# Slots counted by split units, another order of raw units, and a ring of eleven half units for the experts' weights

## The chip, the cores and the metric

The kernel runs on one NeuronCore of a Trainium2 chip. The metric is the device time of one execution in microseconds (us), and lower is better.

## The reference

Two layers of a hybrid backbone act on 256 latent tokens and 256 context tokens of 1024 channels, all in float32. Cut to what matters here:

```python
mod = s_lat @ w_ada[layer] + b_ada[layer]          # six shifts, scales, gates of 1024; context has its own
u = modulate(rmsnorm(h, norm1_g[layer]), sh1, sc1)
... # short gated conv on the first columns of w_in, mLSTM on q, k, v, gates, o
h = h + g1 * (jnp.concatenate([y_conv, y_mlstm], axis=-1) @ w_out[layer])
u2 = modulate(rmsnorm(h, norm2_g[layer]), sh2, sc2)
# layer 0: swiglu(u2, ffn_w1, ffn_w3, ffn_w2) with d_ff 2816, for latent and context tokens
# layer 1: top-2-of-8 experts of d_ff 2816, for the 256 latent tokens
h = h + g2 * channel_mixer(...)
return rmsnorm(h, final_norm_g)
```

## The kernel before

All weights lie in DRAM as a stream of units of 128 x 2048 floats (1.05 MB). SyncE (SP) loads each unit in two halves of 128 x 1024 (512 KB) into one of three tiles `raw[n % 3]`, n being the unit's position in the stream. Each float32 product is made of three TensorE (PE) matmuls at full rate: ScalarE (ACT) rounds a half unit to `whi` (L632), VectorE (DVE) makes `wlo = raw - whi` (L913), and `mm3` multiplies high by high, high by low and low by high (L1455 to L1457). `whi` and `wlo` have three slots each, also chosen by `n % 3`. SP may load the half at position n once DVE has finished with that of n - 3 (semaphore `lo_ready`), ACT may round into a slot once PE has finished the unit that held it (`unit_used`, counted by `holder(n)`), and PE waits for `lo_ready` in `arrived`.

Every engine runs a program of its own in a fixed order; ACT and DVE call `split_to(n)`, which splits all units up to position n, at places written out by hand. So a split can stand behind another wait of the same engine.

The stages are: the first modulation columns (`rows`, `turn_rows`, L1513, L1524: one row of the weights times the condition, turned into columns); the conv projection `conv0` in six units (`columns`), between them the modulation units of `ADA_LATER` (PE turns a row with `turn_rows`, DVE stores it in `modulation`, L973, and that frees the bank); the mLSTM; the output projection; the FFN in 34 units n = 0 to 33; layer 1 likewise; the routing; and the experts, a loop of 8 experts of 33 units. In the FFN some positions hold raw units: modulation weights that are not split but weighed by DVE directly (`weigh`, L932 and L934) into `acc`, and added up on PE by `sum_chunk` (L1535) after FFN unit `SUM_AFTER`. `RAW_AFTER` says behind which FFN unit each of them stands. The first half of a chunk's weighing waits until PE has summed the chunk two before it (`chunk_earlier`), as they share `acc`.

`columns(units, ...)` takes one or two units; of two it waits for both and then goes through the eight channel blocks kt, taking both units in each. The DMA program for the experts is `load_rest`, a loop over the three slots.

Of the kernel before, what the change touches and what calls it, by code (L numbers as in the profile page):

```python
# [13 lines left out]
P = 128  # L14
D = 1024
KT = D // P
# [28 lines left out]
RAW_AFTER.update({2 * i + 2 if i < 12 else 13 + i: (*ADA_LAT[i // 2], i % 2) for i in range(16)})  # L45
# [51 lines left out]
assert (N_UNITS + 2) % SLOTS == 0 and NE * UPE % SLOTS == 0  # L97
# [47 lines left out]
STATIC = UNIT_AT["moe"] + 2  # L145
assert STATIC % SLOTS == 0
# [176 lines left out]
def backbone(nc, stream, tokens, params, out):  # L323
# [5 lines left out]
    with ctx:  # L329
# [9 lines left out]
        h = sb("h", [P, KT, NT])  # L339
        u_hi = sb("u_hi", [P, KT, NT], f32r)  # L340
# [97 lines left out]
        raw_loaded = [[sem(f"raw_loaded{i}_{half}") for half in range(2)] for i in range(SLOTS)]  # L438
        hi_ready, lo_ready, unit_used = sem("hi_ready"), sem("lo_ready"), sem("unit_used")
# [71 lines left out]

        def bank_of(name):
            return bank[FILLS.at[name][0]]
# [52 lines left out]
        def unit_loops(kind, extra=None):  # L566
            n = UNIT_LOOP[kind]
            out = {unit_used: n, hi_ready: 2 * n, lo_ready: 2 * n,
                   **{s: 16 * n // SLOTS for halves in raw_loaded for s in halves}}
            out.update(extra or {})  # L570
            return out
# [5 lines left out]
        def _(sp):  # L577
# [6 lines left out]
            for n in range(SLOTS, STATIC):  # L584
                for half, c in enumerate(HALVES):
                    sp.wait_ge(lo_ready, 2 * (n - SLOTS) + half + 1)
                    sp.dma_start(raw[n % SLOTS][:, c], stream[STREAM[n][0], :, c]
                                 ).then_inc(raw_loaded[n % SLOTS][half], 16)

            def load_rest(first, turns, back):  # L590

                with sp.Fori(0, turns) as i:
                    for j in range(SLOTS):
                        slot = (first + j) % SLOTS
                        for half, c in enumerate(HALVES):
                            sp.wait_ge(lo_ready, i * (2 * SLOTS) + (2 * (first + j - SLOTS) + half + 1))
                            sp.dma_start(raw[slot][:, c],
                                         stream[ds(i * SLOTS + (first + j - back), 1), :, c]
                                         .rearrange("a p n -> p (a n)")).then_inc(raw_loaded[slot][half], 16)


            load_rest(STATIC, (N_UNITS + 2 - STATIC) // SLOTS, 0)
            sp.wait_ge(npass_ready, 1)
            passes = sp.value_load(npass[0:1, 0:1], min_val=1, max_val=2)
            with sp.If(passes > 1):

                load_rest(N_UNITS + 2, NE * UPE // SLOTS, NE * UPE)
# [10 lines left out]
        def _(act):  # L618
# [6 lines left out]
            def split(n):  # L625
# [3 lines left out]
                for half, c in enumerate(HALVES):  # L629
                    loaded = raw_loaded[n % SLOTS][half]  # L630
                    act.wait_ge(loaded, t.at(loaded, 16 * (n // SLOTS + 1)))
                    nc.scalar.activation(whi[n % SLOTS][:, c], raw[n % SLOTS][:, c], ACT.Copy).then_inc(hi_ready, 1)  # L632
# [268 lines left out]
        def _(dve):  # L901
# [7 lines left out]
            def split(n):  # L909

                for i, c in enumerate(HALVES):
                    dve.wait_ge(hi_ready, t.at(hi_ready, 2 * ORDINAL[n] + 1 + i))
                    TTn(wlo[n % SLOTS][:, c], raw[n % SLOTS][:, c], whi[n % SLOTS][:, c].bitcast(f32),  # L913
# [145 lines left out]
            for l in range(DEPTH):  # L1059
# [5 lines left out]
                for c in range(6):  # L1065
                    split_to(POS[f"conv{l}", c] + 2)
                    if c < CT:
                        dve.wait_ge(*t.full(f"conv {l} {c} 0"))
                        if l == 0 and c in ADA_LATER:
                            split_to(POS[f"conv{l}", c] + 3)  # L1070
# [22 lines left out]
                    if l == 0:  # L1093
                        for cc in ADA_LATER.get(c - 1, []):
# [355 lines left out]
        def _(pe):  # L1450
# [8 lines left out]
            def arrived(n, half=1):  # L1459

                pe.wait_ge(lo_ready, t.at(lo_ready, 2 * n + half + 1))
                return n % SLOTS
# [86 lines left out]
            def columns(units, width, kts, names, hi, lo, before=None, last_kt=KT - 1, js=(0, 1)):  # L1549
# [4 lines left out]
                for i, u in enumerate(units):  # L1554
                    sl = arrived(u)
                    for j in js:
                        if 0 in kts:
                            pe.wait_ge(*t.free(names[i][j]))
                for kt in kts:
                    if before:  # L1560
# [567 lines left out]
```

## Time and profile before

| | |
|---|---|
| median of 3 runs | 1819.35 us (1815.72 to 1820.04) |
| the profiled execution's own time | 1819.76 us |
| its span, first to last instruction | 1817.8 us |
| mean granted TensorE clock | 0.967 |
| busy PE, DVE, ACT | 1711.6, 1338.7, 973.3 us |
| read from HBM | 405.49 MB, 224 GB/s over the span |
| conv0 of layer 0 | 58.5 to about 170 us |
| FFN of layer 0 | 362 to 756 us |
| experts | 980 to 1802 us |

Columns are explained where they occur below. The idle time in brackets behind an instruction is what its engine waited before it, and what ended the wait. A busy PE is counted until the modelled end of a matmul, about 0.4 us after its start, though the next one starts 0.23 us after it; so a short wait on PE costs more or less than its idle figure, and is best read from the starts.

### The profile page before, as it was taken

To read this page: it belongs to the slowest core of one execution; us is meant where nothing else is said; L and a number is where in the kernel's file an instruction comes from. 1 tells how busy PE (TensorE), PEld (TensorE's weight loads), DVE (VectorE), ACT (ScalarE), POOL (GpSimd) and SP (SyncE) were. 2 spreads that over 40 slices of the span, in tenths; PEclk is the share of its full clock that TensorE was granted. 3 is DMA by queue.
4 is the path that set the end of the run, shared out by engine and by line. 5 is a ranking of instruction groups with operands and counts; after the bars stand their busy time and mean duration, and the time that the engine had idled before them with its cause. 6 is when DMAs were issued, how large, how long until landed. Compare 5 with 4: busy or idle time off the path is not lost.

```text
span 1817.8 us, 25506 instructions
## 1 busy us (share of the span) xinstructions
PE 1711.6 (94%) x8420; PEld 1400.9 (77%) x8420; DVE 1338.7 (74%) x1832; ACT 973.3 (54%) x1240; POOL 40.8 (2%) x35
## 2 busy tenths in 40 slices
PE   5789998899999999899888999999999999999997
PEld 2566887778888887788777787888878787877876
DVE  6665557486766644567465988898888898889887
ACT  6334236332222212342354777777777787777775
POOL 0000000200000000200110000000000000000000
PEclk7899999999999999899987999999999999999998
DMA  7365221246455544253132999999899999999995
GB/s 291 119 207 186 70 71 37 80 148 220 154 195 177 171 139 141 92 163 98 42 116 83 359 340 334 348 320 361 304 361 317 347 350 324 361 310 360 318 345 207
DMA packets 111229, 407.41 MB, mean 224 GB/s; under 512 B 12352, under 2 KB 12352, under 8 KB 111040
## 3 DMA queue, kind: packets, MB, share of 16 engines
q1 hardware_dynamic: 111168, 406.59, 64.1%
q8 instruction: 40, 0.66, 0.1%
q14 instruction: 21, 0.17, 0.0%
HBM read 405.49 MB, written 1.05 MB: 224 GB/s over the span
## 4 chain that ended last, share of the span: by engine, by line
PE 55%; DMA 16%; DVE 13%; issue 7%; ACT 6%; DVEq 1%; ACTq 0%; POOL 0%; SPq 0%; POOLq 0%
PE bank L1455 16%; DMA raw<-stream 16%; PE bank L1457 16%; PE bank L1456 16%; DVE wlo L913 8%; ACT whi L632 4%; PE bank L1868 2%; DVE h L1383 1%; PE bank L1535 1%; PE bank L1599 1%; PE bank L1513 1%; PE bank L1733 1%; PE bank L1484 1%; DVE hid L1420 0%; PE bank L1524 0%
## 5 line engine op out<-in xcount | busy, mean ns | idle before, releaser
L632 ACT ACTIVATE whi<-raw 128x1024 fp32r<-128x1024 f32 x712 | 735.7, 1057 | 464.0 <-PE bank L1457 267.6
L913 DVE TENSOR_TENSOR wlo<-raw,whi 128x1024 fp32r<-128x1024 f32 x712 | 847.2, 1222 | 146.0 <-ACT whi L632 131.3
L1455 PE MATMUL bank<-whi,xe_hi 128*128 128x512 f32 (+1 forms) x768 | 294.2, 383 | 6.4 <-DVE wlo L913 5.7
L1457 PE MATMUL bank<-whi,xe_lo 128*128 128x512 f32 (+1 forms) x768 | 287.3, 374 | 0.0
L1456 PE MATMUL bank<-wlo,xe_hi 128*128 128x512 f32 (+1 forms) x768 | 286.8, 373 | 0.0
L1455 PE MATMUL bank<-u_hi,whi 128*128 128x512 f32 (+1 forms) x672 | 253.2, 377 | 32.5 <-DVE wlo L913 12.6
L1456 PE MATMUL bank<-u_lo,whi 128*128 128x512 f32 (+1 forms) x672 | 250.1, 372 | 0.0
L1457 PE MATMUL bank<-u_hi,wlo 128*128 128x512 f32 (+1 forms) x672 | 249.8, 372 | 0.0
L1455 PEld LDWEIGHTS bank<-whi,xe_hi 128*128 128x128 f32 x768 | 144.3, 188 | 44.6 <-DVE wlo L913 20.1
L1455 PEld LDWEIGHTS bank<-u_hi,whi 128*128 128x128 f32 x672 | 131.1, 195 | 56.8 <-DVE wlo L913 19.6
L1457 PEld LDWEIGHTS bank<-whi,xe_lo 128*128 128x128 f32 x768 | 144.3, 188 | 27.1
L1456 PEld LDWEIGHTS bank<-wlo,xe_hi 128*128 128x128 f32 x768 | 144.6, 188 | 23.9
L1457 PEld LDWEIGHTS bank<-u_hi,wlo 128*128 128x128 f32 x672 | 130.8, 195 | 21.2
L1456 PEld LDWEIGHTS bank<-u_lo,whi 128*128 128x128 f32 x672 | 131.3, 195 | 20.3
L1455 PE MATMUL bank<-whi,hT_hi 128*128 128x512 f32 x352 | 142.2, 404 | 1.6 <-DVE wlo L913 1.1
L1457 PE MATMUL bank<-whi,hT_lo 128*128 128x512 f32 x352 | 138.6, 394 | 0.0
L1456 PE MATMUL bank<-wlo,hT_hi 128*128 128x512 f32 x352 | 138.2, 393 | 0.0
L934 DVE SCALAR_TENSOR_TENSOR acc<-raw,condf,acc 128x512 f32<-128x512 f32 x140 | 101.4, 749 | 3.1
L1455 PE MATMUL bank<-whi,u_hi 128*128 128x512 f32 x224 | 92.2, 412 | 2.7 <-DVE v L1201 1.9
L1457 PE MATMUL bank<-whi,u_lo 128*128 128x512 f32 x224 | 88.9, 397 | 0.0
L1456 PE MATMUL bank<-wlo,u_hi 128*128 128x512 f32 x224 | 88.7, 396 | 0.0
L1455 PEld LDWEIGHTS bank<-whi,hT_hi 128*128 128x128 f32 x352 | 66.5, 189 | 23.5 <-DVE wlo L913 10.3
(238 smaller groups left out, 1895.4 us busy)
## 6 DMA issues: line engine op xcount, KB each, us to landing
raw<-stream SPq DMA_DIRECT2D x768, 512.0 KB, 5.8
h<-tokens SPq DMA_DIRECT2D x1, 2048.0 KB, 14.1
out<-result SPq DMA_DIRECT2D x2, 512.0 KB, 2.6
par<-params SPq DMA_DIRECT2D x1, 721.5 KB, 4.2
```

What stands on the lines that cost most here:

```text
L632: nc.scalar.activation(whi[n % SLOTS][:, c], raw[n % SLOTS][:, c], ACT.Copy).then_inc(hi_ready, 1)
L913: TTn(wlo[n % SLOTS][:, c], raw[n % SLOTS][:, c], whi[n % SLOTS][:, c].bitcast(f32), ALU.subtract).then_inc(lo_ready, 1)
L934: last = STT(dst, src, by, dst, ALU.mult, ALU.add)
L1383: last = STT(h[:, kt, 0:SEQ], ps[:, 256 * j:256 * j + 256], mod_col(1, 5, kt, 0), h[:, kt, 0:SEQ], ALU.mult, ALU.add)
L1455: mm(dst, a_hi, b_hi, start=start, stop=False)
L1456: mm(dst, a_hi, b_lo, start=False, stop=False)
L1457: return mm(dst, a_lo, b_hi, start=False, stop=stop)
L1484: ins = mm(bank_of(f"norm {tag}")[:, tt:tt + 1], src[:, tt * P:tt * P + P], ones[:, 0:1], start=first and tt == 0, stop=kt == KT - 1 and t ...
L1513: last = mm(ps[0:4, :], cond4[:, kt, :], w[sl][:, kk * 512:kk * 512 + 512], start=kt == 0 and w is whi, stop=kt == KT - 1 and w is wlo)
L1535: last = mm(ps[:, 2 * j + s:2 * j + s + 1], acc[:, tile, j * P:j * P + P], ones[:, 0:1], start=True, stop=True)
L1599: last = nc.tensor.transpose(ps[:, hd * P:hd * P + P], src[:, a, hd:hd + 1].broadcast_to([P, P]), ident)
L1868: last = mm(ps[:, j * P:j * P + P], src[:, tt, kt * P:kt * P + P], pick[:, tt, ds(e, 1), :].rearrange("p a s -> p (a s)") if not isinstanc ...
```

## The change

Five things change. `whi` and `wlo` slots go by a unit's number among the split ones, `slot_of_split`, no longer by its position, so that a raw unit takes no slot of them; `holder` follows. The last four raw units stand behind FFN units 25, 27, 29 and 30 (before 25 to 28). In conv0 DVE does `modulation` of the chunk before as soon as the conv unit's bank is full, ahead of the next split and of the conv arithmetic. `columns(..., apart=True)` in the first pair of conv0 and of the FFN takes the steps in the order of kt + 2.5 i, i being the unit, and waits for the second unit only at its first step. And the experts' raw halves lie in a ring of eleven: six in the three `raw` tiles and five in `raw_more`, where `u_hi` and `u_lo` were, loaded from the point at which PE has turned the last of these ("utok 7").

```diff
-RAW_AFTER.update({2 * i + 2 if i < 12 else 13 + i: (*ADA_LAT[i // 2], i % 2) for i in range(16)})
+RAW_AFTER.update({f: (*ADA_LAT[i // 2], i % 2) for i, f in enumerate((*range(2, 26, 2), 25, 27, 29, 30))})
...
+RING = 11
+assert 2 * UPE % RING == 0 and NE * UPE % RING == 0
...
 def holder(pos):
 
-    q = pos - SLOTS
-    while q >= 0 and not STREAM[q][1]:
-        q -= SLOTS
-    return ORDINAL[q] + 1 if q >= 0 else 0
+    return max(0, ORDINAL[pos] - SLOTS + 1)
+
+
+def slot_of_split(pos):
+
+    return ORDINAL[pos] % SLOTS
...
+            raw_more = tensors(stack)("raw_more", [P, RING - 2 * SLOTS, UNIT // 2])
...
+        def raw_half(n, half):
+
+
+            if n < MOE:
+                return raw[n % SLOTS][:, HALVES[half]], raw_loaded[n % SLOTS][half], 16 * (n // SLOTS + 1)
+            m = 2 * (n - MOE) + half
+            r = m % RING
+            if r < 2 * SLOTS:
+                where = raw[(MOE + r // 2) % SLOTS][:, HALVES[r % 2]]
+            else:
+                where = raw_more[:, r - 2 * SLOTS, :]
+            return where, ring_loaded[r], 16 * (m // RING + 1)
...
+            sp.wait_ge(*Counts(sp).full("utok 7"))
+            for m in range(2 * SLOTS, 26):
+                n, half = MOE + m // 2, m % 2
+                if m >= RING:
+                    sp.wait_ge(lo_ready, 2 * MOE + m - RING + 1)
+                where, loaded, _ = raw_half(n, half)
+                sp.dma_start(where, stream[n, :, HALVES[half]]).then_inc(loaded, 16)
+
+            def load_rest(m0, turns, unit):
 
                 with sp.Fori(0, turns) as i:
...
+                    for j in range(2 * RING):
+                        where, loaded, _ = raw_half(MOE + (m0 + j) // 2, j % 2)
+                        sp.wait_ge(lo_ready, i * (2 * RING) + (2 * MOE + m0 + j - RING + 1))
...
                     split_to(POS[f"conv{l}", c] + 2)
                     if c < CT:
                         dve.wait_ge(*t.full(f"conv {l} {c} 0"))
-                        if l == 0 and c in ADA_LATER:
-                            split_to(POS[f"conv{l}", c] + 3)
+                        if l == 0:
+                            for cc in ADA_LATER.get(c - 1, []):
+                                modulation(0, cc, f"turn {cc}")
+                            if c in ADA_LATER:
+                                split_to(POS[f"conv{l}", c] + 3)
...
-                        for cc in ADA_LATER.get(c - 1, []):
+                        for cc in ADA_LATER.get(c - 1, []) if c >= CT else []:
                             modulation(0, cc, f"turn {cc}")
...
+                steps = [(kt, i) for kt in kts for i in range(len(units))]
+                if apart:
+                    steps = sorted(steps, key=lambda s: s[0] + 2.5 * s[1])
+                begun, seen = set(), set()
+                for kt, i in steps:
+                    u = units[i]
+                    if i not in begun:
+                        begun.add(i)
+                        arrived(u)
...
-                columns(u[0:2], W, range(KT), names[0:2], u_hi, u_lo, u_part)
+                columns(u[0:2], W, range(KT), names[0:2], u_hi, u_lo, u_part, apart=l == 0)
...
-                            columns([at, POS["ffn", 1]], NT, range(KT), names, u_hi, u_lo, u_ready)
+                            columns([at, POS["ffn", 1]], NT, range(KT), names, u_hi, u_lo, u_ready,
+                                    apart=True)
```

DVE around conv units 2 and 3, before; `mod<-bank` is `modulation`, `wlo<-raw,whi` a split, `t` and `conv` the conv arithmetic of the unit:

```order
L1083 SCALAR_TENSOR_TENSOR conv<-t,par,conv 128x4x63
L1083 SCALAR_TENSOR_TENSOR conv<-t,par,conv 128x255
L973 TENSOR_TENSOR mod<-bank,par 128x8
L913 TENSOR_TENSOR wlo<-raw,whi 128x1024 x2
L965 COPY ada_row_later<-bank 4x512
L913 TENSOR_TENSOR wlo<-raw,whi 128x1024 x4
L1073 TENSOR_TENSOR t<-bank,diag 128x512
```

The same place of the changed kernel, from the end of the arithmetic of unit 2 to that of unit 3:

```order
L1109 SCALAR_TENSOR_TENSOR conv<-t,par,conv 128x255
L936 TENSOR_TENSOR wlo<-raw,whi 128x1024 x2
L988 COPY ada_row_later<-bank 4x512
L936 TENSOR_TENSOR wlo<-raw,whi 128x1024 x2
L996 TENSOR_TENSOR mod<-bank,par 128x8
L936 TENSOR_TENSOR wlo<-raw,whi 128x1024 x2
L1099 TENSOR_TENSOR t<-bank,diag 128x512
```

`modulation` has moved from behind the conv arithmetic of its unit to ahead of the last split that precedes it.

DVE around FFN unit 26, before; `acc<-raw` is a raw unit being weighed, and the row of L932 is the first of chunk (1, 11), which waits for the sum of chunk (1, 9):

```order
L913 TENSOR_TENSOR wlo<-raw,whi 128x1024 x2
L1309 TENSOR_TENSOR hid<-bank,sil 128x512 x2
L1313 TENSOR_TENSOR hid_lo<-hid,hid_hi 128x512 x2
L932 TENSOR_SCALAR acc<-raw,condf 128x512
L934 SCALAR_TENSOR_TENSOR acc<-raw,condf,acc 128x512 x3
L913 TENSOR_TENSOR wlo<-raw,whi 128x1024 x2
L973 TENSOR_TENSOR mod<-bank,par 128x8
L977 SCALAR_TENSOR_TENSOR gain<-mod,par 128x8
```

The same place of the changed kernel; the weighing ahead of the split is now the second half of chunk (1, 10), which waits for no sum:

```order
L1335 TENSOR_TENSOR hid<-bank,sil 128x512 x2
L1339 TENSOR_TENSOR hid_lo<-hid,hid_hi 128x512 x2
L957 SCALAR_TENSOR_TENSOR acc<-raw,condf,acc 128x512 x4
L936 TENSOR_TENSOR wlo<-raw,whi 128x1024 x2
L996 TENSOR_TENSOR mod<-bank,par 128x8
L1000 SCALAR_TENSOR_TENSOR gain<-mod,par 128x8
L936 TENSOR_TENSOR wlo<-raw,whi 128x1024 x2
L996 TENSOR_TENSOR mod<-bank,par 128x4
```

The row with the wait for a sum has moved to behind the store of `mod` and `gain`.

## Rows read from the trace of the kernel before

**Rows 1.** Timeline of PE: start, us, instruction, idle time before it and its releaser

```profile
58.53 0.76 PE L1455 MATMUL bank<-u_hi,whi 128*128 128x512 f32 x1 [4.86 <-DVE wlo L913]
...
85.74 0.40 PE L1513 MATMUL bank<-whi,cond 128*4 128x512 f32 x1 [1.88 <-DVE wlo L913]
...
89.14 0.50 PE L1455 MATMUL bank<-u_hi,whi 128*128 128x512 f32 x1 [1.18 <-DVE wlo L913]
...
107.66 0.47 PE L1455 MATMUL bank<-u_hi,whi 128*128 128x512 f32 x1 [2.58 <-DVE mod L973]
...
387.98 0.50 PE L1455 MATMUL bank<-u_hi,whi 128*128 128x512 f32 x1 [2.25 <-DVE wlo L913]
...
686.04 0.77 PE L1455 MATMUL bank<-u_hi,whi 128*128 128x512 f32 x1 [5.50 <-DVE mod L973]
```

**Rows 2.** Waits of the whole span: us in total, times, longest

```profile
PE bank L1455 <- DVE mod L973: 10.7, 3, 5.5
```

**Rows 3.** Experts by stretch: us, busy us (x) of PE, PEld, DVE, ACT, POOL, clock, DMA share, GB/s

```profile
1002.20:1070.23 68.03, 67.00 (x324) 54.90 (x323) 60.55 (x56) 52.26 (x56) 0.00 (x0) 1.00 0.99 362
1070.23:1173.18 102.95, 101.57 (x490) 82.54 (x490) 90.56 (x92) 78.69 (x85) 0.00 (x0) 1.00 0.94 335
...
1377.92:1478.83 100.91, 99.85 (x484) 82.01 (x485) 90.53 (x91) 78.38 (x84) 0.00 (x0) 1.00 0.95 339
```

**Rows 4.** Waits between 1070.23 and 1787.07 us, seven experts

```profile
ACT whi L632 <- DMA raw<-stream: 128.8, 249, 2.2
...
PEld bank L1455 <- DVE wlo L913: 28.0, 55, 1.1
```

**Rows 5.** Timeline of DVE in the first stages

```profile
48.74 2.35 DVE L913 TENSOR_TENSOR wlo<-raw,whi 128x1024 fp32r<-128x1024 f32 x2
...
55.68 2.35 DVE L913 TENSOR_TENSOR wlo<-raw,whi 128x1024 fp32r<-128x1024 f32 x2
...
84.46 4.63 DVE L913 TENSOR_TENSOR wlo<-raw,whi 128x1024 fp32r<-128x1024 f32 x4
...
102.01 2.36 DVE L913 TENSOR_TENSOR wlo<-raw,whi 128x1024 fp32r<-128x1024 f32 x2 [4.72 <-ACT whi L632]
...
107.35 0.17 DVE L973 TENSOR_TENSOR mod<-bank,par 128x8 f32<-128x8 f32 x1
```

**Rows 6.** Stretches of the first stages and the FFN, columns as in rows 3

```profile
51.40:58.50 7.10, 1.84 (x8) 1.78 (x9) 5.01 (x11) 0.91 (x2) 0.00 (x0) 0.50 0.46 149
58.50:61.60 3.10, 3.07 (x7) 2.47 (x8) 3.00 (x8) 2.75 (x5) 0.00 (x0) 0.50 0.86 267
61.60:81.80 20.20, 20.20 (x90) 16.60 (x89) 5.00 (x10) 2.88 (x7) 0.00 (x0) 1.00 0.19 61
...
126.50:129.90 3.40, 3.40 (x10) 2.63 (x9) 3.40 (x4) 0.00 (x0) 0.00 (x0) 0.50 0.41 120
...
686.00:689.70 3.70, 3.66 (x9) 2.95 (x10) 3.52 (x6) 2.88 (x4) 0.00 (x0) 0.50 0.83 278
```

**Rows 7.** Timelines of ACT and DVE in the FFN

```profile
384.40 3.90 ACT L632 ACTIVATE whi<-raw 128x1024 fp32r<-128x1024 f32 x4 [11.59 <-PE bank L1457]
...
680.58 0.49 DVE L932 TENSOR_SCALAR acc<-raw,condf 128x512 f32<-128x512 f32 x1 [10.78 <-PE bank L1535]
```

**Rows 8.** Groups by line: instructions, count, busy us, mean ns

```profile
L1040 DVE SCALAR_TENSOR_TENSOR u_lo<-scaled,mod,u_hi 128x256 fp32r<-128x256 f32 x56 | 24.8, 479 | 1.8 <-ACT u_hi L671 1.8
```

**Rows 9.** Timeline of PE and of its weight loads (PEld) within an expert

```profile
1097.09 0.39 PE L1457 MATMUL bank<-whi,xe_lo 128*128 128x512 f32 x1
1097.99 0.50 PE L1455 MATMUL bank<-whi,xe_hi 128*128 128x512 f32 x1 [0.50 <-DVE wlo L913]
...
1144.29 0.40 PE L1457 MATMUL bank<-whi,hT_lo 128*128 128x512 f32 x1
...
1144.69 0.19 PEld L1455 LDWEIGHTS bank<-whi,hT_hi 128*128 128x128 f32 x1 [0.43 <-DVE wlo L913]
...
1145.03 0.39 PE L1456 MATMUL bank<-wlo,hT_hi 128*128 128x512 f32 x1
```

More of the change, by code:

```diff
@@ L605, in _ @@
             with sp.If(passes > 1):
[L607 removed]
+                load_rest(2 * NE * UPE + 4, NE * UPE // RING, MOE + 2)
             with sp.Else():
@@ L629, in split @@
                 for half, c in enumerate(HALVES):
-                    loaded = raw_loaded[n % SLOTS][half]
-                    act.wait_ge(loaded, t.at(loaded, 16 * (n // SLOTS + 1)))
-                    nc.scalar.activation(whi[n % SLOTS][:, c], raw[n % SLOTS][:, c], ACT.Copy).then_inc(hi_ready, 1)
+                    src, loaded, count = raw_half(n, half)
+                    act.wait_ge(loaded, t.at(loaded, count))
+                    nc.scalar.activation(whi[slot_of_split(n)][:, c], src, ACT.Copy).then_inc(hi_ready, 1)
             ahead = [0]
@@ L1547, in _, with columns @@
                 turn_rows(i, ADA_FIRST[i])
-            def columns(units, width, kts, names, hi, lo, before=None, last_kt=KT - 1, js=(0, 1)):
-                for i, u in enumerate(units):
-                    sl = arrived(u)
-                    for j in js:
[L1557 to L1560, printed above, removed]
-                        before(kt)
-                    for i, u in enumerate(units):
-                        sl = u % SLOTS
-                        for j in js:
-                            w = slice(kt * 256 + j * P, kt * 256 + j * P + P)
-                            last = mm3(bank_of(names[i][j])[:, 0:width], whi[sl][:, w], wlo[sl][:, w],
-                                       hi[:, kt, 0:width], lo[:, kt, 0:width], kt == 0, kt == last_kt)
-                        if kt == last_kt:
-                            last.then_inc(unit_used, 1)
+            def columns(units, width, kts, names, hi, lo, before=None, last_kt=KT - 1, js=(0, 1), apart=False):
+                steps = [(kt, i) for kt in kts for i in range(len(units))]
[7 more added lines that the diff above has]
+                        arrived(u)
+                        for j in js:
+                            if 0 in kts:
+                                pe.wait_ge(*t.free(names[i][j]))
+                    if before and kt not in seen:
+                        seen.add(kt)
+                        before(kt)
+                    sl = slot_of_split(u)
+                    for j in js:
+                        w = slice(kt * 256 + j * P, kt * 256 + j * P + P)
+                        last = mm3(bank_of(names[i][j])[:, 0:width], whi[sl][:, w], wlo[sl][:, w],
+                                   hi[:, kt, 0:width], lo[:, kt, 0:width], kt == 0, kt == last_kt)
+                    if kt == last_kt:
+                        last.then_inc(unit_used, 1)
             for l in range(DEPTH):
```

31 lines of the change are left out of this document (13 added, 18 removed).

## The prediction

> **What bounds the kernel now.** I read the waits first, then the timeline of PE for each wait, then stretches of the stages. PE is the engine the others work for, so what counts is where PE stands still. The reader is to see three kinds of standing still.
>
> In conv0 of layer 0, PE waits 4.86 us before its first matmul, 1.88 and 1.18 us behind the first pair of units, and 2.58 us ahead of unit 3; the same wait stands once more, 18.5 us later, ahead of unit 4 [rows 1]. The last kind is named by its releaser: `mod` L973, the store of a modulation chunk, which keeps a bank. All its waits together are 10.7 us in three [rows 2], so the third is one of 5.5 us: that at 686.04, in the FFN [rows 1]. The FFN has one more, 2.25 us at 387.98, where a split is late [rows 1].
>
> Four times the clock stands at 1.2 GHz (0.50) just around or behind such a wait [rows 6]: from 51.40 to 61.60, 126.50 to 129.90, 686.00 to 689.70, and once more for 3.4 us behind the wait at 387.98. In such a stretch PE issues 10 matmuls in 3.40 us where it issues 90 in 20.20 us at 2.4 GHz, 0.224 us each [rows 6].
>
> In the experts PE is busy 101.57 of 102.95 us, but that hides short waits, because a matmul is counted as busy for 0.39 us and the next one starts after 0.23. What shows them is the weight load: 28.0 us in 55 waits for `wlo`, over seven experts, while ACT waits 128.8 us in 249 waits for a half unit to land [rows 4]. There DMA works at a share of 0.94 with 335 GB/s; that it can do more shows in 1002 to 1070, 362 GB/s at a share of 0.99 [rows 3].
>
> **The change part by part.** A: the first pair of conv0. The second unit's split ends at 55.68 + 2.35 = 58.03, the first's at 48.74 + 2.35 = 51.09 [rows 5], and PE's rows and turn of a chunk end at about 53.7 (4.86 before 58.53 [rows 1]). In the new order PE has 18 matmuls of the first unit (three kt of six) before it needs the second. The clock is at 0.50 then. It rose 3.1 us after the matmuls had begun (58.50 to 61.60) [rows 6]; if it rises as late after an earlier beginning or somewhat later, by about 58.2, PE does 10 of the 18 at 0.45 us each till 58.2, the other 8 by 60.0, and the remaining 78 of the 96 at 0.224 by 77.5. Before, the 96 began at 58.53, lost 1.5 us to the half clock, and ended at 58.53 + 21.5 + 1.6 = 81.6. Gain 4.1. Bounds: 2.3 if the clock stays at 0.50 up to 61.60; 4.9 is the whole wait.
>
> B: what follows the pair. Its first unit now ends three steps of six matmuls (4.1 us) ahead of the pair, before one step (1.4 us). DVE's chain hangs on that: conv arithmetic, then the two splits at 84.46 to 89.09 [rows 5], which PE waited for (1.88 + 1.18 = 3.1 us). 2.7 us earlier, the first split is on time. The second needs the slot of the pair's second unit, so ACT can round it only after the pair's end: copy 0.6, rounding 2.0, split, done about 4.7 us behind the end, where PE has 3.9 us of rows to do. So 0.8 us remain: gain 2.3. Bounds 0 to 3.1.
>
> C: the two waits for `mod` in conv0. The split that stands ahead of it ends at 102.01 + 2.36 = 104.37, the store at 107.52, and PE starts at 107.66 [rows 1, 5]. With the store moved ahead (0.17 us; it needs PE's turn, which comes straight behind the unit), PE's start hangs on the split. Both splits end before PE is through its rows, 2.58 us ahead of its start. Gain 2 x 2.58 = 5.2; the store may push the split by 0.2, and the arithmetic now done later is needed by nobody at once. Bounds 4 to 5.5. Behind the second of the two stands a stretch at half clock: 10 matmuls in 3.40 us against 15 [rows 6], 1.2 us by count, 1.7 by clock. I take 1.5 (0 to 1.7).
>
> D: the wait at 387.98. ACT rounds FFN unit 2 only at 384.40, 11.59 us after it became idle, released by PE [rows 7]: by position its slot was that of FFN unit 0, as a raw unit stands between. Counted by split units it is that of the last out unit, long free. ACT can round it in those 11.59 us, and DVE, which idles ahead of it, too. Gain 2.3 (2.25 [rows 1]; bounds 2 and 2.4), and 1.4 of the stretch at 0.50 behind it (0 to 1.7).
>
> E: the wait at 686.04. DVE stood 10.78 us for PE's sum (L1535) before it could weigh the first half of chunk (1, 11), and the split and the store of `mod` that PE's next unit needed stood behind that [rows 7]. In the new order a half that waits for no sum stands there, so `mod` is stored some 10 us earlier, under the unit that PE is then in. Gain 5.5, and of the stretch behind it, 9 matmuls in 3.70 us against 16.5 [rows 6], 1.7. Bounds 4.5 to 7.3. The chunk sums move to 29 and 32; PE does as many as before, and the bank each takes is next used two units or more later, 20 us for a store of 0.2. The slot counting costs nothing elsewhere: DVE and ACT split FFN units one unit ahead, under 10.7 us of matmuls each.
>
> The `apart` order in the FFN I cost at 0. There u_lo for one kt takes DVE four instructions of 0.48 us [rows 8], 1.9 us, and six matmuls 1.4, so PE could wait 0.5 us a step in the first three: up to 1.5 us. What hides it is that PE begins at half clock, as in conv0 (2.7 us for six). With that cover gone it costs 1.5.
>
> F: the experts. In the example in rows 9 the load's idle time of 0.43 costs PE (0.40 - 0.23) + (0.34 - 0.23) = 0.28 us by the starts, 65%. So the 28.0 us cost 18.2. One wait in each expert is no load's: that at 1097.99 costs 0.90 - 0.23 + 0.11 = 0.78 [rows 9], and stands behind DVE's addition of the expert's output to `h`; 7 x 0.78 = 5.5. That leaves 12.7 for seven experts, 1.8 each. A second way: the seven stretches have a mean of (1787.07 - 1070.23) / 7 = 102.4 us, the fastest, with the same work, 100.91 [rows 3, 4]; 1.5 x 8 = 12. I take 12.5 for all eight. The ring lets loads run 11 half units ahead of DVE, not 6: 11 x 1.53 = 17 us. An expert is 33 x 1.049 = 34.6 MB; at 362 GB/s 95.6 us, under the 101 that PE then needs, so DMA can keep up. The nine loads that now wait for "utok 7" (about 961, against 936 for four of them before) have till 984 to land: nine at 1.45 us are 13. Bounds: 5, if half of the waits have their cause in DVE's own order; 19, if small waits at the gather go as well.
>
> The Trainium skill ("DMA: Bandwidth & Descriptors", Where 436 GB/s comes from) gives about 358 GB/s as a core's share of HBM. The ceiling in rows 3 is 362, so the trace agrees; by either number DMA would be no bound at 343 GB/s.
>
> Sum: 4.1 + 2.3 + 5.2 + 1.5 + 2.3 + 1.4 + 5.5 + 1.7 + 12.5 = 36.5. The profiled execution took 1819.8, 0.4 above the median of the runs. 1819.8 - 36.5 = 1783.3, and by the median 1782.9: I say 1783.
>
> **The rivals.** 1. The ring brings little: ACT's waits for loads are only the form in which DVE's own fullness shows. For it: DVE is busy 90.56 of 102.95 us, and a just-in-time chain ends in a wait anyway. Against: the fastest expert has the same DVE time. F is then 2, the time 1793.5.
>
> 2. The early gains are given back: the clock keeps its low stretches, and in conv0 DVE's order makes the next split late. A is 2.3, B 0, the three stretches 0: 24 - 8.7, with F as forecast 1792.
>
> 3. The pace of matmuls itself quickens once nothing waits. In conv0 at a DMA share of 0.19 it is 0.224 us, in the experts 0.23 [rows 6, 9], so at most 0.006 x 372 = 2.2 us an expert: 1783 - 18 = 1765. Against: the bytes per expert stay the same. The Trainium skill ("TensorE: Matmul & The Clock Gate", Part 1) has 215.7 ns for back-to-back matmuls of 512 columns; by that the experts would fall to DMA's 95.6 us, 6.8 less each, 54 in all, and the time to about 1741; no row here comes near that pace.
>
> 4. Slower: DVE becomes the bound. 30 of 66 half units are then read from `raw_more`, at another place in memory. If splits from there take longer than 1.22 us, DVE passes PE's 101 us at 0.33 us more each (91 + 10), uses up F at 0.38, and the whole gain at (105.4 - 91) / 30 = 0.48 more. At 0.6 more an expert is 109 us: +53 - 24, 1848. Nothing in the trace speaks for it: splits from all three `raw` tiles take the same time.
>
> 5. The change doesn't do what it says, since other waits stand ready right behind each: within 0.3%, 1819.
>
> **How the numbers follow.** Chances: forecast 0.74, rival 1 0.11, rival 2 0.07, rival 3 0.03, rival 4 0.03, rival 5 0.02. The forecast's own range, from the bounds of F and A mostly, is 1775 to 1793; to reach rivals 1 and 2 with their spread it goes to 1798, and I leave the rest out. A measurement of this kernel can tell about 0.3% (5.5 us) from no change. Faster holds the forecast, rivals 1 to 3: 0.95, less 0.01 for several misses together: 0.94. Same 0.03, slower 0.03.
>
> **What would show it.** A: PE's first matmul of conv0 near 53.8, a wait for `wlo` near 60 at most. C and E: no row of PE waiting for `mod`. D: ACT rounding FFN unit 2 near 373 minus what was gained before. The FFN then shows clock 1.00 throughout behind its start. F: an expert in about 100.9 us, ACT's waits for loads near nothing, and those for PE in their place; DMA share 0.94 or more at 343 GB/s. Wrong would make it: landings still just in time with eleven in flight, splits from `raw_more` that take longer, or DVE standing ahead of PE in conv0 at another instruction.

## The result, and the profile after

The changed kernel takes 1770.73 us (median of four runs, 1769.62 to 1771.89). The kernel before took 1817.59 us on the same chip (1815.72 to 1820.04). The ratio is 0.973, with a 95% interval from 0.9705 to 0.9756: 46.9 us less, where 36.5 were forecast. 1771 lies below the whole range, 1775 to 1798. The two profiled executions have spans of 1817.8 and 1770.0 us, 47.8 apart, and these are compared here.

PE's timeline of the changed kernel, at the rows that answer to [rows 1] (start, us, instruction, idle time before it and its releaser). The mapping is: 58.53 before is now 53.49, 89.14 is 82.00, 107.66 is 97.81, 387.98 is 371.36, and 686.04 is 662.00.

```profile
53.49 0.80 PE L1481 MATMUL bank<-u_hi,whi 128*128 128x512 f32 x1
...
82.00 0.50 PE L1481 MATMUL bank<-u_hi,whi 128*128 128x512 f32 x1 [0.73 <-DVE wlo L936]
...
97.81 0.39 PE L1481 MATMUL bank<-u_hi,whi 128*128 128x512 f32 x1
...
371.36 0.39 PE L1481 MATMUL bank<-u_hi,whi 128*128 128x512 f32 x1
...
662.00 0.48 PE L1481 MATMUL bank<-u_hi,whi 128*128 128x512 f32 x1
```

Of the seven waits of [rows 1] (that of 2.58 us counts twice) one is left, 0.73 us at 82.00; the rows behind the first pair, once 1.88 us late, follow it at once. No row of PE waits for `mod` any more. The lead, by how much earlier the same matmul now starts, grows from mark to mark: 5.0 us, 7.1, 9.9, 16.6, 24.0.

DVE's timeline in conv0 shows why. Its columns are the same. The store of `mod` now comes before the two splits at 94.90, and waits only for PE's turn.

```profile
87.81 2.34 DVE L936 TENSOR_TENSOR wlo<-raw,whi 128x1024 fp32r<-128x1024 f32 x2
94.30 0.17 DVE L996 TENSOR_TENSOR mod<-bank,par 128x8 f32<-128x8 f32 x1 [4.15 <-PE bank L1550]
94.90 2.36 DVE L936 TENSOR_TENSOR wlo<-raw,whi 128x1024 fp32r<-128x1024 f32 x2 [0.43 <-ACT whi L655]
```

Stretches of the changed kernel, with the columns of [rows 3]: the start of conv0 and the rest of its first pair, the FFN's first pair, the first expert, and two of the seven others.

```profile
51.20:58.00 6.80, 6.27 (x19) 5.33 (x20) 4.71 (x10) 0.91 (x2) 0.00 (x0) 0.51 0.49 161
58.00:77.20 19.20, 19.20 (x87) 15.88 (x85) 10.83 (x23) 7.01 (x11) 0.00 (x0) 1.00 0.32 109
347.77:371.36 23.59, 23.59 (x96) 19.36 (x97) 22.44 (x42) 11.20 (x18) 0.00 (x0) 0.92 0.28 85
939.34:1041.23 101.89, 101.89 (x485) 87.33 (x486) 81.51 (x84) 71.62 (x79) 0.00 (x0) 0.92 0.86 319
1041.23:1140.94 99.71, 99.20 (x493) 83.15 (x491) 89.94 (x92) 76.49 (x84) 0.00 (x0) 1.00 0.94 348
1340.35:1440.07 99.72, 99.20 (x493) 83.14 (x491) 89.94 (x92) 76.50 (x84) 0.00 (x0) 1.00 0.94 347
```

An expert now takes 99.7 us, each of them the same within 0.2 us. Before, the seven went from 100.85 to 103.74. They are cut here at PE's first gather product in each expert. DVE's busy time hardly moved (89.9 in the rows shown, against 90.0 to 92.0 in the seven of before), nor did the bytes.

The waits in seven experts, from 1041.23 to 1739.24 us (us in total, times, longest), which answer to [rows 4]:

```profile
ACT whi L655 <- PE bank L1483: 93.2, 133, 0.9
...
PEld bank L1481 <- DVE wlo L936: 6.6, 7, 0.9
PE bank L1481 <- DVE wlo L936: 3.6, 7, 0.5
```

No engine waits for a load there. ACT waits for PE, that is for a slot, in the place of its 128.8 us for DMA, and of PE's 55 waits for `wlo` seven are left, one in each expert.

From the page of the changed kernel: the shares of the chain that ended last, and two groups by line, splits from the old place and from the new (busy us, mean ns, idle time before them). In the page of before the chain read PE 55% and DMA 16%.

```profile
PE 84%; DVE 7%; issue 4%; ACT 3%; DMA 1%; DVEq 0%; POOL 0%; ACTq 0%; SPq 0%; POOLq 0%
...
L936 DVE TENSOR_TENSOR wlo<-raw_more,whi 128x1024 fp32r<-128x1024 f32 x240 | 282.3, 1220 | 15.3 <-ACT whi L655 11.2
```

A split from `raw_more` takes 1220 ns, as one from `raw` does.

**Where the 47.8 us come from.** 27.1 lie ahead of the first gather (966.45 before, 939.34 now), and 20.6 between the first gather and the last (820.46 us before, 799.90 now). The second number is the surprise. Two views of the kernel before show what the forecast had not counted. First its waits between 1068.75 and 1786.91 us, at PE's gather of the tokens of the next expert (L1868):

```profile
PEld bank L1868 <- DVE hT_lo L1430: 3.2, 5, 0.9
PE bank L1868 <- DVE hT_lo L1430: 2.5, 5, 0.8
```

Then PE's timeline of before within one such gather, and a stretch with the columns of [rows 3] in which the clock fell in mid-expert:

```profile
1171.71 1.00 PE L1868 MATMUL bank<-pick,utok_hi 128*128 x8
1173.18 1.11 PE L1868 MATMUL bank<-pick,utok_lo 128*128 x8 [0.47 <-DVE hT_lo L1430]
```

```profile
1276.50:1280.50 4.00, 4.00 (x15) 3.38 (x15) 3.92 (x6) 2.35 (x3) 0.00 (x0) 0.57 1.01 354
```

The same place in the changed kernel's timeline has no wait; the second eight products start 0.84 us behind the first, not 1.47:

```profile
1140.94 1.00 PE L1902 MATMUL bank<-pick,utok_hi 128*128 x8
1141.78 1.06 PE L1902 MATMUL bank<-pick,utok_lo 128*128 x8
```

I added up the time from one start on PE to the next, by the kind of the product that starts second, over seven experts. The triple products of weights lost 16.3 us of 654, the gathers 3.8 of 28.5, and all else nothing. The clock's fall at 1276.8 lasted 3.4 us and cost 1.7, an estimate at half speed. That leaves 14.6 of the 16.3 for the waits for weights.

### The profile page after: what moved, and what is told of

Read it like the earlier page. It is cut to its first block, busy times and chain, and to the rows that moved or that the text cites. A ratio compares the mean times of both kernels' runs of the same rounds, so it can differ in the third digit from the quotient of the medians.

```text
span 1770.0 us, 25335 instructions
## 1 busy us (share of the span) xinstructions
PE 1690.0 (95%) x8420; PEld 1399.7 (79%) x8420; DVE 1330.3 (75%) x1832; ACT 955.6 (54%) x1240; POOL 41.0 (2%) x35
## 4 chain that ended last, share of the span: by engine, by line
PE 84%; DVE 7%; issue 4%; ACT 3%; DMA 1%; DVEq 0%; POOL 0%; ACTq 0%; SPq 0%; POOLq 0%
PE bank L1481 25%; PE bank L1483 25%; PE bank L1482 24%; DVE wlo L936 3%; PE bank L1902 2%; PE bank L1539 1%; DVE h L1409 1%; PE bank L1990 1%; PE bank L1561 1%; DMA raw<-stream 1%; ACT whi L655 1%; PE bank L1632 1%; PE bank L1766 1%; PE bank L1510 1%; PE bank L1550 1%
## 5 line engine op out<-in xcount | busy, mean ns | idle before, releaser
L655 ACT ACTIVATE whi<-raw 128x1024 fp32r<-128x1024 f32 x472 | 476.7, 1052 | 367.8 <-PE bank L1483 349.7
L936 DVE TENSOR_TENSOR wlo<-raw,whi 128x1024 fp32r<-128x1024 f32 x472 | 556.7, 1220 | 74.1 <-ACT whi L655 69.1
L936 DVE TENSOR_TENSOR wlo<-raw_more,whi 128x1024 fp32r<-128x1024 f32 x240 | 282.3, 1220 | 15.3 <-ACT whi L655 11.2
L655 ACT ACTIVATE whi<-raw_more 128x1024 fp32r<-128x1024 f32 x240 | 242.7, 1054 | 23.0 <-PE bank L1483 21.0
```

The source lines that it names most:

```text
L655: nc.scalar.activation(whi[slot_of_split(n)][:, c], src, ACT.Copy).then_inc(hi_ready, 1)
L936: TTn(wlo[slot_of_split(n)][:, c], raw_half(n, i)[0], whi[slot_of_split(n)][:, c].bitcast(f32), ALU.subtract).then_inc(lo_ready, 1)
```

## The experiments

Each kernel was timed beside the kernel before, in three rounds unless said otherwise. Their shorter diffs are against the changed kernel.

**e1, the ring alone.** Slots by position, the old raw order, the old place of `mod`, and no `apart` go back into the changed kernel; the ring stays.

```diff
-    return max(0, ORDINAL[pos] - SLOTS + 1)
+    q = pos - SLOTS
+    while q >= 0 and not STREAM[q][1]:
+        q -= SLOTS
+    return ORDINAL[q] + 1 if q >= 0 else 0
...
-    return ORDINAL[pos] % SLOTS
+    return pos % SLOTS
...
-                columns(u[0:2], W, range(KT), names[0:2], u_hi, u_lo, u_part, apart=l == 0)
+                columns(u[0:2], W, range(KT), names[0:2], u_hi, u_lo, u_part)
```

> Only the ring of eleven half units, with its start behind 'utok 7', is added to the kernel before; slots, order of raw units, place of the modulation and the order of the two pairs are as before. Theory: late loads cost the experts 20.6 us, so the routing's first gather stays at 966.4, an expert goes from 102.4 to 99.7 us, and the time falls by 20 to 21 us to about 1797. Rival 1 (part of the experts' gain comes from the front of the kernel, by another phase against the loads): an expert is left above 100.5 and the gain is 12 to 15 us. Rival 2 (the clock alone): 2 us.

1794.97 us (1793.17 to 1798.11), ratio 0.985 (0.9829 to 0.9879). The seven experts take 99.71 us on average, as with the whole change. So the ring alone is worth all of the experts' part. The gain is larger than the 20 to 21 us expected, and the first gather did not stay where it was: ahead of it 4.1 us are gone too (962.37 against 966.45). `columns` now waits for the second unit only at that unit's first turn, even without `apart`: PE does the first six matmuls meanwhile, and starts the pair at 53.16, not 58.53.

**e2 and e3, how deep.** The ring keeps its eleven places, but SP issues a load only 6 (e2) or 8 (e3) half units ahead of DVE.

```diff
+AHEAD = 6
...
-                        sp.wait_ge(lo_ready, i * (2 * RING) + (2 * MOE + m0 + j - RING + 1))
+                        sp.wait_ge(lo_ready, i * (2 * RING) + (2 * MOE + m0 + j - AHEAD + 1))
```

> The changed kernel with all its ring tiles, but SP lets a load go only once DVE has finished the half six before it, as in the kernel before (not eleven). Theory (the distance of loads ahead of DVE is what counts, tiles and place nothing): experts back at 102.4 us, the waits for wlo and the one before the gather back, time 1770.7 + 20 = about 1791. Rival (the gain comes from the early start behind the routing, or from landings in another place): experts stay near 99.7 and the time within 3 us of 1771.

> As the run with six, but eight halves ahead. Theory: a load now has two more halves of 1.5 us, 3 us, over the 6.3 us that it takes; the slow stretches of 2 us in the landings are covered, so nearly all is won: experts at 100 us or less, time 1771 to 1774. Rival (depth sets the rate that DMA reaches): gain in proportion, two fifths of 20, experts near 101.3, time near 1783.

e2: 1791.63 us (1787.43 to 1795.69), ratio 0.983 (0.9803 to 0.9865). e3: 1770.34 (1769.35 to 1771.27), ratio 0.971 (0.9688 to 0.9735). The waits of e2 from 1040 to 1740 us:

```profile
ACT whi L656 <- DMA raw<-stream: 89.0, 156, 2.5
...
ACT whi L656 <- DMA raw_more<-stream: 34.3, 72, 2.2
PEld bank L1482 <- DVE wlo L937: 23.6, 42, 1.4
```

Two of e2's experts, and then one of e3, with the columns of [rows 3]:

```profile
1041.15:1144.19 103.04, 100.86 (x493) 82.57 (x491) 90.06 (x92) 78.30 (x84) 0.00 (x0) 1.00 0.94 334
1347.01:1446.84 99.83, 99.33 (x493) 83.01 (x492) 90.63 (x92) 79.02 (x85) 0.00 (x0) 1.00 0.96 345
```

```profile
1040.38:1140.09 99.71, 99.20 (x493) 83.16 (x491) 89.92 (x92) 77.05 (x84) 0.00 (x0) 1.00 0.95 346
```

With a depth of six the waits for loads are back, and the experts take 99.8 to 104.6 us again, 101.87 on average, where the kernel before has 102.59. So more memory alone brings at most 0.7 of the 2.9 us of an expert in this profile; the rest comes with the loads issued further ahead.

**e4, loads of half the size.** The kernel before, whose loads in the experts' loop bring only the first 512 columns of each half unit and leave out the other 512, so that the experts' results are other numbers.

```diff
-                            sp.dma_start(raw[slot][:, c],
-                                         stream[ds(i * SLOTS + (first + j - back), 1), :, c]
+                            sp.dma_start(raw[slot][:, c.start:c.start + UNIT // 4],
+                                         stream[ds(i * SLOTS + (first + j - back), 1), :, c.start:c.start + UNIT // 4]
```

> The kernel before with its ring of six, but each load of the experts' loop brings only the first 512 of its 1024 columns; the rest of the tile keeps what stood there, so the experts' products are other numbers. Theory: with loads of half the bytes none is late, and PE's own pace with DVE's order is all that remains: an expert at 99.7 us as with the ring, the wait before the gather gone, time 1797. Rival (part of the ring's gain isn't lateness but less disturbance or another address): the expert time differs from 99.7 by over 0.5 us.

One profiled execution: 1797.17 us. One expert of it, with the columns of [rows 3]:

```profile
1066.80:1166.52 99.72, 99.22 (x493) 83.15 (x491) 89.92 (x92) 76.74 (x84) 0.00 (x0) 1.00 0.49 174
```

And its waits from 1068 to 1766 us:

```profile
ACT whi L632 <- PE bank L1457: 87.9, 128, 0.9
...
PEld bank L1455 <- DVE wlo L913: 6.6, 7, 0.9
```

With half the bytes the old ring of six reaches the same 99.72 us, and the waits within the gathers are gone too. As the ring of eleven reaches the same time with all the bytes (e1), fewer bytes as such don't explain it. So 99.7 us is what an expert takes when no load is late, the one wait of 0.9 us for `wlo` in each included, and everything above it in the kernel before came from late loads, the gather's waits and probably the dip of the clock among it. The number the forecast had taken for that floor, 100.91, was the best of seven experts that all still waited.

**e11, a depth of seven.** As e2, with 7.

> The changed kernel with loads issued at most 7 half units ahead of VectorE's splits in the experts, where e2 had 6 (experts 101.9 us each on average) and e3 had 8 (99.7 us). Theory: what a depth must cover is the longest time of a half from issue to landing, so nearly all is won at 7: experts 99.7 to 100.3 us, 1770 to 1775 us. Rival, gain in proportion to the depth: experts 100.8 us, 1779 to 1782 us.

1769.41 us (1768.98 to 1771.50), ratio 0.972 (0.9689 to 0.9758). One expert:

```profile
1038.69:1138.41 99.72, 99.21 (x492) 83.16 (x491) 90.06 (x92) 77.51 (x84) 0.00 (x0) 1.00 0.95 348
```

One more half unit ahead of DVE than before is all that the experts wanted. The other four places of the eleven are spare on these traces.

**e5, the first pair of conv0 turn by turn.**

```diff
-                columns(u[0:2], W, range(KT), names[0:2], u_hi, u_lo, u_part, apart=l == 0)
+                columns(u[0:2], W, range(KT), names[0:2], u_hi, u_lo, u_part)
```

> The changed kernel with conv0's first pair again kt by kt, both units in each. Theory (A and B hang on the order of steps): PE waits 4.9 us for the second unit again, the pair ends 4.4 us later, and the waits behind it are 3.4 us again, not 0.9; conv unit 2 starts 7 us later, time about 1778. Rival (B came from other parts, the pair's end is set by the clock): only the pair's 4.4 us, or less, come back: 1773 to 1775.

1774.26 us (1770.27 to 1778.27), ratio 0.974 (0.9718 to 0.9768). This median is the rival's number, 1773 to 1775, and not the 1778 expected. Two of the four runs took 1770.3 and 1770.6 us, no longer than the changed kernel, at a mean granted clock of 0.976 and 0.975; the profiled one took 1777.91 at 0.971, the clock of the changed kernel's profile. So the time doesn't decide here, and the profiles are compared. There the first gather comes at 945.39, 6.1 us later than in the changed kernel. PE's timeline of e5 behind the pair:

```profile
84.73 0.40 PE L1539 MATMUL bank<-whi,cond 128*4 128x512 f32 x1 [1.88 <-DVE wlo L936]
...
88.14 0.50 PE L1481 MATMUL bank<-u_hi,whi 128*128 128x512 f32 x1 [1.19 <-DVE wlo L936]
```

The two waits of [rows 1], 1.88 and 1.18 us, are back, so term B hangs on how far the first unit ends ahead of the pair. The pair itself ends at 80.61, 3.4 us later than 77.20, not the 4.4 expected: PE does the first unit's six matmuls and then waits 1.57 us for the second, where 4.9 had been expected.

**e6, `mod` stored late in conv0.**

```diff
-                        if l == 0:
-                            for cc in ADA_LATER.get(c - 1, []):
-                                modulation(0, cc, f"turn {cc}")
-                            if c in ADA_LATER:
-                                split_to(POS[f"conv{l}", c] + 3)
+                        if l == 0 and c in ADA_LATER:
+                            split_to(POS[f"conv{l}", c] + 3)
...
-                        for cc in ADA_LATER.get(c - 1, []) if c >= CT else []:
+                        for cc in ADA_LATER.get(c - 1, []):
```

> The changed kernel with the modulation of the chunk before again behind the conv arithmetic. Theory: two waits of 2.7 us for mod are back in front of conv units 3 and 4, and a low stretch of the clock behind the second costs 1.6: 7 us, time about 1778. Rival (other waits were ready behind them, or the clock does not follow the waits): 5.5 us or less, 1776.

1775.69 us (1774.10 to 1779.43), ratio 0.975 (0.9738 to 0.9771). PE's timeline of e6:

```profile
100.81 0.47 PE L1478 MATMUL bank<-u_hi,whi 128*128 128x512 f32 x1 [2.59 <-DVE mod L996]
...
119.31 0.47 PE L1478 MATMUL bank<-u_hi,whi 128*128 128x512 f32 x1 [2.59 <-DVE mod L996]
```

Both waits are back at their old length, and behind the second the clock is at 0.50 from 119.8 to 123.2. In the profile the first gather is 7.6 us later; terms C and its clock had 6.7. The median is only 5.0 us above the changed kernel's, the number of the rival, and the profiled execution is the slowest of the four. So the waits and the low stretch are shown, but what they are worth in a median run is 5 to 7.6 us.

**e7, the old order of the raw units.**

```diff
-RAW_AFTER.update({f: (*ADA_LAT[i // 2], i % 2) for i, f in enumerate((*range(2, 26, 2), 25, 27, 29, 30))})
+RAW_AFTER.update({2 * i + 2 if i < 12 else 13 + i: (*ADA_LAT[i // 2], i % 2) for i in range(16)})
```

> The changed kernel with the last four raw units behind FFN units 25 to 28 again. Theory: PE waits 5.6 us for mod ahead of FFN unit 27 and loses 1.7 more to a low clock: 7.3 us, time 1778. Rival (slots by split units would have removed this wait by themselves, since ACT and DVE run further ahead): no more than 1 us, 1771.

1780.16 us (1779.49 to 1781.64), ratio 0.979 (0.9768 to 0.9801). PE's row at the unit in question, and then the stretch behind it:

```profile
665.17 0.76 PE L1481 MATMUL bank<-u_hi,whi 128*128 128x512 f32 x1 [5.51 <-DVE mod L996]
```

```profile
662.60:669.40 6.80, 4.23 (x10) 3.38 (x11) 6.59 (x9) 2.73 (x4) 0.00 (x0) 0.50 0.93 283
```

The wait of 5.5 us is back, and with it the low clock behind it: 5.6 and 2.0 us. Term E stands. The profiled span rose by 7.4 us, where 7.3 were expected, and the median by 9.4.

**e8, slots by position.** Only the edit of `holder` and `slot_of_split` shown with e1.

> The changed kernel with slots and holder by position, as before. Theory: FFN unit 2 waits for the slot of unit 0. But unit 0 now ends 4.1 us ahead of its pair, and rounding, split and the weighing ahead of them take about that: of the 2.2 us of waiting and 1.8 of low clock behind it, 1 us or less is left, time 1771 to 1772, so D was won twice over. Rival (D came from the slots alone): 4 us, time 1775.

1786.62 us (1784.26 to 1789.29), ratio 0.981 (0.9797 to 0.9829): 15 us more than I expected. For FFN unit 2 the expectation held. FFN unit 2 starts at 371.01 without a wait, since the unequal pair alone frees the slot early enough. The miss lies at the end of the FFN. PE's waits of e8 from 660 to 745 us, and then ACT, DVE and PE in its timeline there:

```profile
PEld bank L1484 <- DVE wlo L939: 11.3, 3, 4.2
...
PE bank L1484 <- DVE mod L999: 10.5, 3, 3.8
```

```profile
714.25 3.90 ACT L658 ACTIVATE whi<-raw 128x1024 fp32r<-128x1024 f32 x4 [7.33 <-PE bank L1486]
715.33 2.36 DVE L939 TENSOR_TENSOR wlo<-raw,whi 128x1024 fp32r<-128x1024 f32 x2 [7.69 <-ACT whi L658]
717.61 0.15 DVE L999 TENSOR_TENSOR mod<-bank,par 128x4 f32<-128x4 f32 x1
...
717.91 0.77 PE L1484 MATMUL bank<-hid_hi,whi 128*128 128x512 f32 x1 [3.70 <-DVE mod L999]
```

Read the last place backwards. PE waits for `mod` until 717.91, but `mod` only stands behind the split at 715.33. The split waits for ACT's rounding, and ACT waited 7.33 us for PE to be done with the slot. The wait has the name of `mod`; its cause is the slot.

**e10, slots by position and the old raw order.** The edits of e8 and e7 together.

> The changed kernel with both the slots by position (as e8) and the old order of the raw units (as e7). e8 lost 16 us at the end of the FFN, where e7, with the slots by splits and the old order, lost 7.7 us. Theory: what e8 lost is made by the two together, since in the new order three raw units in a row of four lie near the end and a slot counted by position then waits for a unit used much later. With the old order the loss is that of e7 alone: FFN unit 26 to unit 27 takes 17.4 us, units 29 to 33 37.8 us, the time is 1777 to 1781 us. Rival: slots by position cost time in any order of the raw units: units 29 to 33 take over 40 us again and the time is 1787 us or more.

1779.99 us (1779.29 to 1781.39), ratio 0.978 (0.9745 to 0.9814), the time of e7. FFN units 30 to 33 take 34.5 us, against 41.1 in e8. So slots by position cost nothing in the old order, and 16 us in the new one. (That expectation described the new order loosely: its last raw units stand behind units 25, 27, 29 and 30, those of the old one behind 25 to 28.) Counted in the stream from unit 25 as 0, the new order puts units 25 to 30 at 0, 2, 3, 5, 6, 8 and the raw units between them at 1, 4, 7. By position modulo three all three raw units take the turn of one slot, which they don't use, and six split units share the other two. In the old order they stand at 0, 2, 4, 6, 8, 9, and all three slots take turns. What the forecast priced as D, 2.3 and 1.4 us, is therefore not what the slots are worth. In this kernel they are what makes the new raw order pay at all: without them it is a loss of 6.6 us (e8 against e10), with them a gain of 9.4 (the changed kernel against e7). The two of each pair were timed apart, beside kernels before of 1819.43 and 1821.40, and of 1817.59 and 1819.43. Their profiled spans give 8.9 and 7.4, so the signs are firm and the sizes good to about 2 us.

**e9, the first pair of the FFN turn by turn.**

```diff
                             columns([at, POS["ffn", 1]], NT, range(KT), names, u_hi, u_lo, u_ready,
-                                    apart=True)
+                                    )
```

> The changed kernel, with the two units of the FFN's first pair done turn by turn again. Two parts of the change can each explain that the wait ahead of FFN unit 2 (2.2 us, and 1.8 us of low clock behind it) is gone: slots by the order of the splits, and the unequal pair. e8 kept the pair and took the slots away, and the wait stayed gone. If slots by splits are enough too: unit 2 starts within 0.5 us of the changed kernel's 371.4 us, and the time is 1770 to 1772 us. Rival: the wait is back, unit 2 starts at 373.5 us, and the time is 1774 to 1775 us. Third: the unequal pair costs time of its own (the prediction allowed up to 1.5 us), and the time is 1769 to 1770 us.

1770.55 us (1769.79 to 1771.62), ratio 0.973 (0.9695 to 0.9763). PE's row at FFN unit 2 has no wait:

```profile
369.25 0.39 PE L1481 MATMUL bank<-u_hi,whi 128*128 128x512 f32 x1
```

With e8 this closes D: either part alone takes its wait away. The pair takes 23.4 us here and 23.6 with `apart`. So `apart` in the FFN does nothing in this kernel, neither the 1.5 us of cost that the forecast allowed nor a gain.

**e12, a version meant to beat both.** The counting products stand ahead of the last four turns of tokens, DVE copies three low parts of the tokens earlier, and PE's two waits hold products that nothing reads (8 into the bank of the counts, 12 into that of "utok 2").

```diff
+            ps = bank_of("count")
+            for i in range(8):
+                mm(ps[:, :], u_hi[:, 0, 0:P], u_hi[:, 0, :], start=True, stop=True)
             pe.wait_ge(*t.next(sel_ready))
...
+            for kt in range(4, KT):
+                token_major(7, kt)
+            pe.wait_ge(*t.read("utok 2"))
+            sl = arrived(UNIT_AT["moe"])
+            for i in range(12):
+                mm(bank_of("utok 2")[:, :], whi[sl][:, 0:P], whi[sl][:, 0:512], start=True, stop=True)
```

> A version meant to beat both. In the changed kernel PE waits 3.0 us at 929.4 and 4.0 us at 935.4, and from 931.7 to 955.6 it runs at half clock, the first gather, the products with the gates and the transposes of the picks among it. Here the counting products stand ahead of the last four turns of tokens, VectorE copies three of its four low parts while it would wait for them, and PE fills its two waits with 8 and 12 products of 512 columns that nothing reads. Theory: the first gather starts 2 to 3 us earlier (936.5), and the 14 us of half clock behind it shrink to 7 to 10: 10 us less in all, 1760 us (1757 to 1764). Rival: the clock does not follow such products, or falls anyway, and only the earlier gather is left: 1767 to 1769 us. Rival: the products hold up the gather and nothing is won: 1770 us or more.

Five rounds: 1760.51 us (1758.78 to 1766.85), ratio 0.967 (0.9641 to 0.9698). It is 10.2 us below the changed kernel's median; the two were timed on different chips, beside kernels before of 1817.59 and 1821.40. PE's timeline of the changed kernel at that place, and behind it the stretch at half clock with the columns of [rows 3]:

```profile
932.32 1.11 PE L1855 MATMUL bank<-par,u_lo 128*128 128x128 f32 x4 [2.96 <-ACT utok_hi L666]
...
939.34 1.97 PE L1902 MATMUL bank<-pick,utok_hi 128*128 128x128 f32 x8 [3.97 <-DVE pick L1418]
```

```profile
931.70:955.60 23.90, 19.31 (x84) 18.67 (x85) 8.40 (x23) 8.55 (x14) 0.00 (x0) 0.50 0.54 199
```

The same two views of e12:

```profile
931.07 3.01 PE L1895 MATMUL bank<-whi 128*128 128x512 f32 x12
935.47 1.10 PE L1912 MATMUL bank<-pick,utok_hi 128*128 128x128 f32 x8 [1.39 <-DVE pick L1421]
```

```profile
936.40:950.10 13.70, 13.70 (x63) 13.31 (x63) 2.57 (x5) 4.57 (x7) 0.00 (x0) 0.50 0.65 258
```

The first eight products of the gather take 0.94 us to the next start here, against 1.76. Then the clock falls after all, and the stretch at 0.50 is 13.7 us long, not 23.9. The profiled execution, of 1766.85 us, is 5.2 us shorter in span than that of the changed kernel. The four others took 1758.78 to 1760.52 us, with a mean granted clock of 0.981 or 0.982 against 0.977. By estimate that is 14 to 18 us less at half clock in each, about the length of this stretch. That the clock did not fall at the gather in them would fit, but they were not profiled and no trace shows it. So e12 is faster than both kernels, and how its 10 us divide between the earlier gather and the clock stays open.

## Why the prediction was wrong, point by point

The direction and the places held, and so did the mechanisms of A, B, C and E. D's held in half, and F's missed how far a late load reaches. The sum was 11.3 us short of the profiled executions (36.5 against 47.8), and 8.1 of that lies in F.

- **A**, the first pair: it ends at 77.20, not 81.62, 4.4 us against 4.1. The clock rose at 58.0, as assumed (58.2).
- **B**: from the pair's end to unit 2 it was 7.5 us and is 4.8, so 2.7 against 2.3. The wait of 0.73 at 82.00 is the 0.8 that was to remain.
- **C**: 2.7 and 2.8 us against 2 x 2.58, and 1.7 for the clock against 1.5. e6 gives both back in its profile.
- **D**: 2.2 and 1.8 against 2.3 and 1.4. The size held. The reason was only half of it (e8, e9), and that the raw order leans on the slots was not seen.
- **E**: 5.6 and 1.7 against 5.5 and 1.7 (e7).
- `apart` in the FFN at nothing: held (e9).
- Ahead of the first gather that makes 25.6 us against 24.0; 27.1 were measured. The rest is mainly a dip of the clock that the profiled execution of before had in the second layer and that of after has not. No run ties it to a part of the change, so it counts as luck. It is this row of the kernel before, with the columns of [rows 3]:

```profile
874.00:877.40 3.40, 3.40 (x9) 2.68 (x9) 0.00 (x0) 0.00 (x0) 0.00 (x0) 0.50 0.00 0
```

- **F**, the failed step: "That leaves 12.7 for seven experts" and "I take 12.5 for all eight". It measured 20.6, above its upper bound of 19. Four things were missing. The waits for `wlo` that went were worth 14.6, not 12.7: of the 28.0 us of idle weight loads 6.6 are still there, and 65% of the other 21.4 is 13.9; the last 0.7 the one example of [rows 9] did not give. The gathers lost 3.8: L1868 waiting for `hT_lo`, which the upper bound named and the value left out, though DVE was late there for the same loads (e4). A dip of the clock within an expert cost 1.7. The last 0.4 lie in the first expert. The second way, which seemed to confirm 12, took the fastest expert for the floor; e4 puts the floor 1.2 us lower. The first way left out every cost of a late load that isn't a wait for a weight, and the second took a period that still had such costs for one without.
- Rival 1, that the ring brings little, falls by e1 and e4. Rival 2 falls by the marks above (no low stretch is left at its three places, and B came in full), rival 4 by the 1220 ns of a split from `raw_more`, and rival 5 by the result.
- Rival 3, a quicker pace of the matmuls, falls too, though the time came near its 1765. In the last full stretch of triple products in the changed kernel a start follows the last by 0.23 us, as in [rows 9], and with half of DMA's bytes (e4) an expert takes the same 99.72 us. The Trainium skill ("TensorE: Matmul & The Clock Gate", Part 1) has 215.7 ns from start to start for back-to-back matmuls of 512 columns. The fastest twenty in a row of the changed kernel, each with weights of its own, have 227 ns, and the measurement decides.

## What to carry to other kernels

The gain of a wait removed at its source is not the sum of the waits that bear its name: a late load also delays what stands behind it on each engine, so price the cause by the time of a whole period against its floor, and find the floor with a run that halves the load, not with the best period seen. A prefetch depth can have an edge: here six half units of 512 KB left the periods scattered, seven took the whole gain, and eight and eleven brought nothing more. Two edits of an order written by hand can each be harmless or worth something only in the presence of the other, so an edit that is taken out alone doesn't tell its own worth.

## What the runs showed of the hardware

- Loads of 512 KB issued at most six ahead of DVE's splits give experts of 99.8 to 104.6 us (e2), with 334 and 345 GB/s in the two shown. Seven ahead give 99.7 us each time, with 348 GB/s in the one shown. The transfers are not faster: a load takes 5.9 us from issue to landing in the page of the changed kernel, and 5.8 in that of before.
- Where a wait of 2 to 5.5 us was removed, the stretch at 1.2 GHz behind it was gone too, three times (conv0's unit 4, FFN units 2 and 27), and with it 1.7 to 1.8 us each; e6 and e7 brought it back with the wait. Not every such wait had one: behind the 2.58 us ahead of conv0's unit 3 the clock was 1.00 in the kernel before and in e6. And the dip of before at 874.0 stands behind a wait of 1.86 us for `v` (PE's row at 873.06), which the changed kernel has too, at 847.38, without a dip. These stretches of the changed kernel, at the matmuls behind which [rows 6] and the wait at 387.98 had 0.50, show the three:

```profile
113.44:116.84 3.40, 3.40 (x16) 2.82 (x15) 3.26 (x7) 2.27 (x3) 0.00 (x0) 1.00 0.77 263
371.36:375.00 3.64, 3.64 (x18) 3.01 (x17) 3.54 (x6) 2.25 (x5) 0.00 (x0) 1.00 0.96 330
662.00:665.70 3.70, 3.70 (x18) 3.10 (x18) 2.60 (x4) 2.37 (x4) 0.00 (x0) 1.00 0.18 52
```

- Products that nothing reads held the clock at 2.4 GHz in e12 until 936.4, 1 us into the gather with its products of 128 columns. There it fell in the profiled execution, although PE was busy 13.70 of the 13.70 us behind.
